# The dt projection: split rounded products or one full-precision product on four column quarters of the array

### Which function is being tuned?

```python
u = rms_norm(hid, norm_pre_w)
proj = jnp.einsum('bsd,de->bse', u, w_in.astype(u.dtype))
q, k, v, g_attn, z, xbc, dt_raw = jnp.split(proj, np.cumsum(sizes).tolist(), axis=-1)
...
dt = jax.nn.softplus(dt_raw.astype(jnp.float32) + dt_bias.astype(jnp.float32))
a = -jnp.exp(a_log.astype(jnp.float32))
y = ssd_chunked(xs, dt, a, b_mat, c_mat) + d_skip.astype(jnp.float32)[:, None] * xs.astype(jnp.float32)
```

### What does the change do?

`dt` is one product of plain `float32`: the 16 weight columns, padded with 16 columns of zeros, against `u_hi` and then `u_lo`, both read as `float32`. The four banks of slots write the four 32-partition quarters of one PSUM bank. The products come in two runs of 32, one behind block 5 (`u_hi`) and one behind block 6 (`u_lo`). The split of the weights (one ScalarE and one VectorE instruction) goes, one copy out of PSUM stands for four, and one addition of `step_ratio` goes. What stood behind blocks 6, 10 and 11 stands behind 7, 11 and 12.

```diff
-DT_AT = (0, 2, 4, 5)
-SIZES_AT = 6
-SUMS_AT = 10
-CUM_AT = 11
+DT_AT = (5, 6)
+SIZES_AT = 7
+SUMS_AT = 11
+CUM_AT = 12
...
+        u_hi_f32, u_lo_f32 = (u_part[:, :, :].bitcast(F32) for u_part in (u_hi, u_lo))
...
-        dt_raw = rows("dt_raw", [P, KT, SSM_HEADS])
-        dt_w = rows("dt_w", [P, KT, 2 * SSM_HEADS], F32R)
+        dt_w = rows("dt_w", [P, KT, 2 * SSM_HEADS])
...
-        dt_ps = [ps[0:2 * SSM_HEADS, 6 + r, :] for r in range(2)]
+        dt_ps = ps[:, 6, :]
...
-                    op(dve.tensor_tensor(by_bank(dt_a), by_bank(dt_a), seen_dt[:, :, :, SSM_HEADS:2 * SSM_HEADS], ALU.add))
...
-                            dve.wait_ge(dt_hi_made, 1)
-                            dve.tensor_tensor(dt_w[:, :, SSM_HEADS:2 * SSM_HEADS], dt_raw[:, :, :],
-                                              dt_w[:, :, 0:SSM_HEADS].bitcast(F32), ALU.subtract).then_inc(dt_lo_made, 1)
...
-                def keep_dt(tb):
-                    act.wait_ge(dt_part, tb + 1)
-                    act.activation(pairs(dt_fm[tb * 2 * SSM_HEADS:(tb + 1) * 2 * SSM_HEADS, :]), in_order(dt_ps[tb % 2]), ACT.Copy).then_inc(dt_kept, 1)
+                def keep_dt():
+                    act.wait_ge(dt_part, 1)
+                    act.activation(pairs(dt_fm[:, :]), in_order(dt_ps), ACT.Copy).then_inc(dt_kept, 1)
...
-                    if n - 1 in DT_AT[:-1]:
-                        keep_dt(DT_AT.index(n - 1))
                     if n == DT_AT[-1]:
-                        keep_dt(TB - 1)
+                        keep_dt()
...
-                        if n == 4:
-                            act.wait_ge(dt_in, 16)
-                            act.activation(dt_w[:, :, 0:SSM_HEADS], dt_raw[:, :, :], ACT.Copy).then_inc(dt_hi_made, 1)
...
-                def dt_products(tb):
-
-                    if tb == 0:
-                        pe.wait_ge(dt_lo_made, 1)
-                    if tb >= 2:
-                        pe.wait_ge(dt_kept, tb - 1)
-                    for half in range(2):
-                        wait_read(pe, ("turn_u", 4 * tb + 3, half))
+                def dt_products(part):
+
+                    if part == 0:
+                        pe.wait_ge(dt_in, 16)
+                        for half in range(2):
+                            wait_read(pe, ("turn_u", TT - 1, half))
                     for kk in range(KT):
-                        hi, lo = (slots_of(u[:, kk, :], tb * BANK, BANK, 1) for u in (u_hi, u_lo))
-                        pe.matmul(dt_ps[tb % 2], dt_w[:, kk, :], hi, start=(kk == 0), stop=False)
-                        last = pe.matmul(dt_ps[tb % 2], dt_w[:, kk, :], lo, start=False, stop=(kk == KT - 1))
-                    last.then_inc(dt_part, 1)
+                        for tb in range(TB):
+                            seen = slots_of((u_lo_f32 if part else u_hi_f32)[:, kk, :], tb * BANK, BANK, 1)
+                            last = pe.matmul(dt_ps[tb * 2 * SSM_HEADS:(tb + 1) * 2 * SSM_HEADS, :], dt_w[:, kk, :], seen,
+                                             start=(part == kk == 0), stop=(part == 1 and kk == KT - 1))
+                    if part:
+                        last.then_inc(dt_part, 1)
```

More of the change, by code:

```diff
@@ L513, in build @@
             sem(n) for n in ("haloed", "first_tapped", "tapped", "tanh_made", "item_done"))
-        dt_hi_made, dt_lo_made, dt_part, dt_kept, dt_done, dt_step, dt_shaped = (
-            sem(n) for n in ("dt_hi_made", "dt_lo_made", "dt_part", "dt_kept", "dt_done", "dt_step", "dt_shaped"))
+        dt_part, dt_kept, dt_done, dt_step, dt_shaped = (
+            sem(n) for n in ("dt_part", "dt_kept", "dt_done", "dt_step", "dt_shaped"))
         sums_done, reach_made, sized, late_step = (sem(n) for n in ("sums_done", "reach_made", "sized", "late_step"))
@@ L732, in _ @@
                 sp.dma_start(table[:, :], table_in_).then_inc(table_in, 16)
-                sp.dma_start(dt_raw[:, :, :], w_dt).then_inc(dt_in, 16)
+                sp.dma_start(dt_w[:, :, :], w_dt).then_inc(dt_in, 16)
                 load_x(5)
@@ L1687, in states @@
                                 wait_read(pe, key)
-                            pe.wait_ge(dt_kept, TB)
+                            pe.wait_ge(dt_kept, 1)
                         else:
@@ L1696, in states @@
                     last.then_inc(stated, 1)
-                def dt_products(tb):
-                    if tb == 0:
-                        pe.wait_ge(dt_lo_made, 1)
-                    if tb >= 2:
-                        pe.wait_ge(dt_kept, tb - 1)
-                    for half in range(2):
-                        wait_read(pe, ("turn_u", 4 * tb + 3, half))
-                    for kk in range(KT):
-                        hi, lo = (slots_of(u[:, kk, :], tb * BANK, BANK, 1) for u in (u_hi, u_lo))
-                        pe.matmul(dt_ps[tb % 2], dt_w[:, kk, :], hi, start=(kk == 0), stop=False)
-                        last = pe.matmul(dt_ps[tb % 2], dt_w[:, kk, :], lo, start=False, stop=(kk == KT - 1))
-                    last.then_inc(dt_part, 1)
+                def dt_products(part):
[3 more added lines that the diff above has]
+                            wait_read(pe, ("turn_u", TT - 1, half))
+                    for kk in range(KT):
+                        for tb in range(TB):
[4 more added lines that the diff above has]
+                        last.then_inc(dt_part, 1)
                 def turn_dt():
-                    pe.wait_ge(dt_kept, TB)
+                    pe.wait_ge(dt_kept, 1)
                     for j in range(BANK // P):
@@ L2029 @@
     shared = {"in_w_in": np.stack([by_row(w_in[:, c:c + P]) for c in columns]),
-              "in_w_dt": np.ascontiguousarray(by_row(w_in[:, DT_COL:DT_COL + SSM_HEADS])),
+              "in_w_dt": np.ascontiguousarray(np.pad(by_row(w_in[:, DT_COL:DT_COL + SSM_HEADS]), ((0, 0), (0, 0), (0, SSM_HEADS)))),
               "in_norm_pre_w": np.ascontiguousarray(given["norm_pre_w"]),
```

### Where does the old version spend its time?

One profiled execution on the slowest core, in us unless ns is written; L12 is line 12 of the kernel. 1 busy time (PEld: TensorE's weight loads), 2 busy tenths in 40 slices (PEclk: granted clock), 3 DMA queues, 4 the chain that ended last, 5 costly groups with the idle time before them and its releaser, 6 DMA issues.

```text
span 807.1 us, 11833 instructions; the slowest of 8 cores (803.9 to 807.1 us)
## 1 busy us (share of the span) xinstructions
PE 781.1 (97%) x4666; PEld 658.7 (82%) x4666; DVE 405.6 (50%) x741; ACT 353.7 (44%) x703; POOL 179.5 (22%) x139
## 2 busy tenths in 40 slices
PE   6789999999999999999999999999999999999997
PEld 4567787888888888888888888888888888888885
DVE  5567586657656565566351341525233241524554
ACT  5566453356455453563433341524333242424542
POOL 4322051303113123031322223212222222021001
PEclk9899999999999999999999999999999999999999
DMA  8340020101101001011221111110111111014911
GB/s 248 123 128 4 2 78 27 53 2 52 53 1 53 27 28 53 1 52 53 73 78 53 53 54 53 52 30 26 56 48 53 53 53 53 27 53 120 313 64 52
DMA packets 17944, 49.51 MB, mean 61 GB/s; under 512 B 1633, under 2 KB 5857, under 8 KB 17890
## 3 DMA queue, kind: packets, MB, share of 16 engines
q1 hardware_dynamic: 17618, 47.72, 19.5%
q0 software_dynamic: 272, 1.05, 0.4%
HBM read 46.66 MB, written 1.05 MB: 59 GB/s over the span
## 4 chain that ended last, share of the span: by engine, by line
PE 86%; DVE 3%; ACT 1%; issue 1%; DVEq 0%; POOLq 0%; ACTq 0%; POOL 0%
PE ps L1656 20%; PE ps L1658 20%; PE ps L1657 20%; PE ps L1847 3%; PE ps L1818 3%; PE ps L1694 3%; PE ps L1875 2%; PE ps L1677 2%; PE ps L1903 2%; PE ps L1904 2%; PE ps L1905 2%; PE ps L1836 2%; PE ps L1768 1%; DVE conv_out L926 1%; PE ps L1770 1%
## 5 line engine op out<-in xcount | busy, mean ns | idle before, releaser
L1656 PE MATMUL ps<-u_hi,w_hi 128*128 128x512 f32 (+3 forms) x944 | 341.7, 362 | 0.0
L1658 PE MATMUL ps<-u_hi,w_lo 128*128 128x512 f32 (+3 forms) x944 | 331.6, 351 | 0.0
L1657 PE MATMUL ps<-u_lo,w_hi 128*128 128x512 f32 (+3 forms) x944 | 331.1, 351 | 0.0
L790 POOL TENSOR_TENSOR w_lo<-w_raw,w_hi 128x1024 fp32r<-128x1024 f32 x52 | 128.3, 2467 | 493.9 <-ACT w_hi L1278 493.9
L1658 PEld LDWEIGHTS ps<-u_hi,w_lo 128*128 128x128 f32 x944 | 178.7, 189 | 22.5
L1656 PEld LDWEIGHTS ps<-u_hi,w_hi 128*128 128x128 f32 x944 | 179.4, 190 | 21.1 <-issue 0.5
L1657 PEld LDWEIGHTS ps<-u_lo,w_hi 128*128 128x128 f32 x944 | 179.3, 190 | 20.0
L926 DVE SCALAR_TENSOR_TENSOR conv_out<-conv_in,table,conv_out 128x512 f32<-128x512 f32 (+1 forms) x132 | 115.9, 878 | 14.3 <-ACT conv_out L1319 11.0
L1331 ACT ACTIVATE tanh<-conv_out 128x512 f32<-128x512 f32 (+1 forms) x44 | 26.4, 601 | 94.0 <-DVE conv_out L926 94.0
L1169 DVE TENSOR_TENSOR keys_lo<-ps,keys_hi 128x256 fp32r<-128x256 f32 (+2 forms) x40 | 15.9, 434 | 91.6 <-ACT keys_hi L1460 91.6
L1278 ACT ACTIVATE w_hi<-w_raw 128x1024 fp32r<-128x1024 f32 x52 | 54.5, 1047 | 3.0 <-PE ps L1658 3.0
(11 more groups left out here) (198 smaller groups left out, 927.2 us busy)
## 6 DMA issues: line engine op xcount, KB each, us to landing
w_raw<-in_w_in SPq DMA_DIRECT2D x52, 512.0 KB, 3.5
late<-in_w_out SPq DMA_DIRECT2D x16, 512.0 KB, 9.9
x_tok<-in_x SPq DMA_DIRECT2D x14, 512.0 KB, 5.3
x_tok_last<-in_x SPq DMA_DIRECT2D x2, 512.0 KB, 8.3
late<-y POOLq DMA_DIRECT2D x1, 1024.0 KB, 5.7
x_res<-in_x SPq DMA_DIRECT2D x1, 1024.0 KB, 12.2
out<-o_tok SPq DMA_DIRECT2D x4, 256.0 KB, 2.1
masks<-in_masks SPq DMA_DIRECT2D x1, 896.0 KB, 4.6
```

The lines of the kernel that those rows point to most:

```text
L790: pool.tensor_tensor(w_lo[t % LOW_RING][:, :, :], w_raw[t % LOW_RING][:, :, :], w_hi[t % HIGH_RING][:, :, :].bitcast(F32), ALU.subtract).t ...
L1656: pe.matmul(dst, hi[:, kk, :], u_of[kk], start=(kk == 0), stop=False)
L1657: pe.matmul(dst, hi[:, kk, :], u_of[KT + kk], start=False, stop=False)
L1658: last = pe.matmul(dst, lo[:, kk, :], u_of[kk], start=False, stop=(kk == KT - 1))
```

### How long did it take before?

| what | value |
|---|---|
| time, median of 3 runs (lowest to highest) | 808.83 us (807.92 to 830.01) |
| the profiled execution: time, span of its slowest core | 809.04 us, 807.1 us |
| spans of the 8 cores | 803.9 to 807.1 us |
| mean granted TensorE clock of the cores | 0.995 to 0.997 |
| busy: TensorE, VectorE, ScalarE, GpSimd | 97%, 50%, 44%, 22% |
| chain that ended last: share of TensorE, of VectorE | 86%, 3% |
| first and last dt matmul start, second bank | 58.11 and 61.62 us |
| first dt matmul starts, third and fourth bank | 78.73 and 90.18 us |
| transposes of `dt` start | 95.34 us |

### What was predicted before the run?

TensorE, busy 97% of the span, was taken as the bound, with VectorE setting the pace in the start. Start -11, fourth bank -3.75, new products +15.5, wait ahead of the sums +5: about +6, 814.5 us; range 804 to 826.

### Faster or slower?

Change in run time: +0.83%.

The changed kernel takes 815.24 us (814.98 to 816.31) against 808.89 us before on the same chip: ratio 1.0083, 95% interval 1.0068 to 1.0098, so 6 to 7 us slower. The forecast was 814.5 us.

What follows compares the result with a forecast made beforehand.

Steps and rivals of the forecast that it cites:

- Four quarters at once: dt products on TensorE: if four column quarters run at once, 64 products take 14.1 us; 15.5 allowed.
- The start: Up to the sixth block: 22 us of dt removed, but VectorE sets the pace next; TensorE expected 11 us earlier.
- the last bank's 3.75: Fourth bank of old dt products, outside the start: its removal gives back 3.75 us more.
- the 4.44 us wait of before: Start of the kernel before: the first bank of dt waits 4.44 us for its split weights, then runs 6.29 us.
- The chain behind the transposes: Behind the dt transposes: w_hi goes ahead of the tanh; VectorE's step sizes chain starts some 6 us later against TensorE.
- the wait ahead of the sums: TensorE's 1.04 us wait ahead of the sums, behind the step sizes' chain: claimed to grow by about 5 us.
- The sum: Whole kernel: -11 (start) - 3.75 (fourth bank) + 15.5 (new products) + 5 (wait) = about +6 us, 814.5 us.
- The way to a slower end: dt products: only two quarters meet at a time, dt takes 28 us, the time is 827 us; slower: chance 0.13.

### Why was the prediction right about the time, and where its steps missed?

The cause of the 6 to 7 us is ScalarE's fixed order, brought out by the later place of the dt chain, and not the full-precision product. With the chain one block later, its first VectorE step stands behind a tanh that stands behind a w_hi copy which waits 5.62 us for the end of block 7. Moving that one copy behind the block's own work brought the changed kernel from 1.0083 to 1.0011 of the time before (810.93 us against 810.32), and TensorE's way from block 8 to block 12 from 22.2 us down to between 16.4 and 16.8 us (17.1 us before the change). Moving the old split products to the new places, without any full-precision product, cost as much (ratio 1.0095); and with both full-precision runs behind block 5 and the chain in its old place the time was that of before (ratio 0.9993).

Step by step:

- **Four quarters at once.** The forecast was that if four column quarters run at once, as two halves do elsewhere in the kernel, the 64 products take 14.1 us; it then allowed 15.5. They took 14.0 us, two runs of 7.0: the allowance was too much by 1.5 us, the rate of 1.72 ns a column over four was right. In the trace four records start within 0.02 us of each other, every 0.43 us, which is what one record takes on one quarter alone. With the banks one after another a run took 22.6 us and the kernel 847.51 us. The Trainium skill's page "TensorE: Matmul & The Clock Gate" (section "Why this matters for your kernels") gives 2.38 times for three tiles of 32 columns. This trace has more, four of them for the time of one, over runs of sixteen such groups.
- **The start.** 22 us of dt work and waiting were to leave the start and the block behind it, and only 11 us plus the last bank's 3.75 to come back, since VectorE sets the pace there. TensorE reached the dt products behind block 5 9.97 us earlier on the slowest cores, 10.4 us by the medians of the eight. The step holds, and the miss of 1 us or less isn't clear of the 3 us by which the cores of one execution differ there. The forecast left out that TensorE waits 3.00 us for VectorE's u_lo at 40.65 us and then runs at 1.2 GHz until 47.5: the 4.44 us wait of before, with half clock behind it, was replaced by a shorter one of the same kind.
- **The chain behind the transposes.** The forecast saw that the w_hi copy stands ahead of the tanh and that the chain of the step sizes would begin about 6 us later against TensorE; it began 9.30 us after the transposes of dt, where it had been 0.69, so 8.6 us later. Of these, 1.8 us are VectorE's step between the tanh and the chain, which took 2.47 us instead of 0.69 while GpSimd worked on the weights that the late copy had released; the forecast didn't have that. It put the cost, 5 us, at the wait ahead of the sums. That place is wrong: the wait stayed at 1.04 us on the slowest core, and on four cores it was gone. The step that failed is the assumption that TensorE would run on as far as the sums. ScalarE waits for the same chain before it empties the PSUM banks of blocks 7 and 8, so TensorE stopped earlier than at the sums: 1.94 us ahead of block 10 and 1.21 us ahead of block 11. From block 8 to block 12 every core took 22.2 to 22.3 us instead of 17.1, 5.1 us more. The lower clock in there (0.53 from 115.9 to 119.5 us on the slowest core) adds nothing to that: on the four cores where the clock held through block 10, the wait ahead of block 11 was 2.7 us and the way as long. Another stretch at half clock (129.6 to 133.0) follows, and behind block 12 the slowest core loses 1.7 us more, which the forecast didn't have. With the copy moved such a stretch was still there (0.81 from 120.9 to 130.0 us), so it isn't shown to come from the copy. And TensorE waited for VectorE not only in the start, as the forecast began: a wait of 0.80 us for it stood ahead of block 12 in the kernel before, and was 1.23 us after.
- **The sum.** -11 - 3.75 + 15.5 + 5 was +6. By the traces of the slowest cores it is -9.97 for the start, +10.6 from there to block 8 (two runs of 7.0 us in the place of one bank of 3.75, and their edges), +5.1 from block 8 to 12 and +1.7 behind it: 7.5 us between the spans, where the medians of the times are 6.4 us apart. That the total was met to within 1 us is in part luck: the 1.5 us too much for the products stood against the start and the 1.7 us that were left out, and the 5 us for the chain met 5.1 us that came about elsewhere.

The way to a slower end that the forecast named, two quarters at a time and 28 us of dt, did not happen.

### What carries over to other kernels?

Before work is moved to a later block, read, engine by engine, what stands ahead of it in the new block's order: here a copy that waits for the block's last matmul cost some 6 us, while the new product in place of the old one, both late, was worth less than 1 us from its start to the transposes. A chain that is late shows first where its engines also free buffers, not at the step that consumes its result. A stretch at the lower clock is no loss by itself: where TensorE's next block waited for ScalarE anyway, it only took the place of waiting. Work taken out of a stretch in which TensorE waits for another engine comes back only as far as that engine's pace allows: 10 us of some 18 here (a wait of 4.44 us, a bank of 6.29 us and two of 3.75).

### What did the runs show of the hardware?

Matmuls of `float32` on four 32-column quarters ran four at a time with no loss against one (0.43 us a record for 512 columns, one or four), but only where they stood beside each other in TensorE's queue: with 8 products of a quarter in a row, the next quarter's joined only for the last two of them, and a run of 32 took 22.6 us instead of 7.07.

A VectorE instruction over 128x512 elements (the product with the tanh) took 2.47 us on all eight cores where GpSimd's w_lo, 2.40 us over 128x1024, ran beside it, and 0.69 us in the kernel before, where it did not.
